# Inverting key lengths and output spreads on ScalarE by logarithm and exponential

## The chip, the cores and the metric

The kernel runs on one core of one Trainium2 chip. The metric is device time in microseconds (us); less is better. Engines are named as the profile names them: PE (TensorE, matrix products), DVE (VectorE), ACT (ScalarE), POOL (GpSimd), SP (SyncE, which here only starts transfers).

## The reference, cut to what matters

Two transformer-like blocks run one after the other on 256 frames of width 2048. The change touches one part of the second block, the RWKV-7 time mixing, at two places where a square root is inverted:

```python
kk = kk / jnp.maximum(jnp.sqrt(jnp.sum(kk * kk, axis=-1, keepdims=True)), 1e-12)   # key lengths
...
y = rwkv7_recurrence(rh, dh, kh, vh, -kk, kk * ah)
mu = jnp.mean(y, axis=-1, keepdims=True)
var = jnp.mean(jnp.square(y - mu), axis=-1, keepdims=True)
y = ((y - mu) * lax.rsqrt(var + LNX_EPS)).reshape(B, S, D)                         # output spreads
y = y * lnx_w.astype(f32) + lnx_b.astype(f32)
out = ((y + bonus) * g).astype(w_o.dtype) @ w_o
```

The sums run over the 64 channels of a head; there are 32 heads.

## The kernel before, in words

The program is a row of phases that share all engines. In most phases TensorE multiplies by weights that stream in from memory. Between the phase `rw_v` (values of the time mixing) and the phase `rw_o` (its output product) stands the recurrent stage: eight turns of a Python loop (`for i in range(8)`, written out in the program), each of which takes two pairs of heads, s = 0 and s = 1, as 128 x 256 tiles. Tiles of s = 0 appear in the profile under the name `g` and those of s = 1 under `a_scratch`; PSUM banks appear as `side` and `proj`.

Turn i does three things at once. It solves the triangular systems of turn i by doubling, in six levels (`for lv in range(6)`): at each level TensorE makes a product, ScalarE copies it out of PSUM (`PP`, L2170; its count is `rw_pc`), TensorE multiplies again (L2462), VectorE selects and transposes the result (L2496, L2694), and the next level starts. It prepares turn j = i + 1: gates, key lengths, decays. And it finishes turn fin = i - 1: means, spreads, scale, gate. After the levels comes `joint`, the products that carry the state (L2289 to L2393), which start with the systems of turn j.

The order on each engine is written out by hand in `rw_tensor`, `rw_scalar`, `rw_vector` and `rw_pool`; an engine takes its instructions strictly in that order, and semaphores hold one back until what it needs is there. Counts such as `pv(j, s)` are the value that a semaphore has reached when pair s of turn j is done.

What concerns the change. At level 1, after it copied `AK` out (L2125), ScalarE takes the roots of the key lengths of turn j (`lengths`, L2110) and then the roots of the output spreads of turn fin (`spreads`, L2141), and then the PP copies of level 2. POOL raises the key lengths to at least 1e-12 (`floor`, L2030). VectorE inverts them (L2540) and multiplies the keys (L2541), for s = 0 behind level 2 and for s = 1 at level 5. It inverts the spreads (L2616) for s = 0 ahead of the systems of the next turn (L2496, L2600) and for s = 1 after `read` (L2576), ahead of the scale and the gates (L2622 to L2636), the splitting of weights for the next turn (L258) and the keys of the next turn but one (L2514), on which ScalarE's squares (L2105) and gates (L2098) wait. The gates use a sigmoid, the decays (L2115 to L2120, levels 2 and 3) an exponential. ScalarE's function tables are loaded by an instruction of its own, ACT_TABLE_LOAD, which stands in the program ahead of the first activation that needs another table.

After turn 7 the outputs of that turn are finished by themselves (`centre(LAST)` to `split_low`), and `rw_o` can go on.

Of the kernel before, what the change touches and what calls it, by code (L numbers as in the profile page):

```python
# [21 lines left out]
ACT = mybir.ActivationFunctionType  # L22
ALU = mybir.AluOpType
# [5 lines left out]
S = 256  # L29
# [32 lines left out]
def two_block_kernel(nc, a, out, stop=6):  # L62
# [8 lines left out]
    with ExitStack() as ctx:  # L71
# [21 lines left out]
        def sb(name, shape, dt=F32):  # L93
            return ctx.enter_context(nc.sbuf_tensor(name, shape, dt))
# [11 lines left out]
        eps, eps_ln = sb("eps", [P, 1]), sb("eps_ln", [P, 1])  # L106
# [7 lines left out]
        q = [ctx.enter_context(nc.psum_tensor(f"side{i}", [P, 512], F32)) for i in range(6)]  # L114
# [4 lines left out]
        def sem(name):  # L119

            if name not in names:
                names[name] = ctx.enter_context(nc.semaphore(name))
            return names[name]
# [111 lines left out]
        def phase_done(eng, name):  # L235

            m_end = M0[name] + COUNT[name]
            eng.wait_ge(sem("proj_out0"), (m_end + 1) // 2)
            eng.wait_ge(sem("proj_out1"), m_end // 2)
# [1674 lines left out]
        RW_T, RW_C, RW_S = rw_layout()  # L1914
        chunks = lambda t: t.rearrange("p (c n) -> p c n", n=P)
        rng = lambda h: slice(64 * h, 64 * h + 64)
        LAST = 7
# [27 lines left out]
        def pv(j, s):  # L1945

            return 2 * j + s + 1

        def rw_begin(eng):

            phase_done(eng, "rw_v")

        def early(j, s):

            return (q[3 * s + 2][:, 0:S], q[3 * s + 2][:, S:2 * S]) if j == 0 else (ps[s][:, S:2 * S], ps[s][:, S:2 * S])
# [21 lines left out]
        def rw_pool(pool):  # L1977
            def load(j):
                for s in range(2):
                    if j:  # L1980
                        pool.wait_ge(sem("rw_rk"), pv(j - 1, s))
                        pool.wait_ge(sem("rw_rt"), pv(j - 1, s))
                        pool.wait_ge(sem("rw_kt"), pv(j - 1, s))
                    pool.dma_start(RW_T[s]["in"], spill_ap[0:2, 2 * j + s].rearrange("x p n -> p x n")).then_inc(sem(f"rw_in{s}"), 16)
# [10 lines left out]
            def clear_u():  # L1995
                for s in range(2):
                    o = pool.memset(RW_C[s]["U"], 0.0)
                o.then_inc(*once("rw_uz"))
# [24 lines left out]
                    pool.wait_ge(sem("rw_kk0"), pv(j, s))  # L2023
                    pool.tensor_tensor(t["in"][:, 1, :], t["in"][:, 1, :], t["t"], ALU.mult).then_inc(sem("rw_k1"), 1)

            def floor(j):
                for s in range(2):
                    t = RW_T[s]
                    pool.wait_ge(sem("rw_nrm"), pv(j, s))
                    pool.tensor_scalar(t["sq"], t["sq"], 1e-12, None, ALU.max).then_inc(sem("rw_max"), 1)  # L2030

            def decayed(j):
                for s in range(2):
# [13 lines left out]
            def ahead(t):  # L2047
                if t == 0:
                    pool.wait_ge(sem("xs_done"), 96)
                    pool.wait_ge(sem("lora_done"), 4)  # L2050
                    for x, w in enumerate(("rwkv_w2_2", "rwkv_a2_2")):
                        pool.dma_start(G[0:96, 2 + x, :], a[w][0][:, 0:S]).then_inc(sem("first_in"), 16)
                    for b in range(2):
                        pool.wait_ge(sem(f"spilled{b}"), 16 * 16)
                    load(0)
                    clear_u()
                    pool.wait_ge(sem("masks"), 1)
                    reset_t(0)
                if t == 3:
                    keys(0)  # L2060
                if t == 5:
                    floor(0)
                if t == 6:
                    decayed(0)
                if t == 8:
                    load_values(0)
                    load(1)
# [5 lines left out]
            for i in range(8):  # L2073
                j = i + 1
                mask(i, "AK", ALU.is_gt)
                if i < LAST:
                    keys(j)
                mask(i, "RB", ALU.is_ge)
                if i < LAST:
                    floor(j)  # L2080
                mask(i, "RK", ALU.is_ge)
                if i < LAST:
                    load_values(j)
                    decayed(j)
                    reset_t(j)
                    if j < LAST:
                        load(j + 1)

        def rw_scalar(act):
# [17 lines left out]
            def lengths(j):  # L2107
                for s in range(2):
                    act.wait_ge(sem("rw_ss"), pv(j, s))
                    act.activation(RW_T[s]["sq"], early(j, s)[0], ACT.Sqrt).then_inc(sem("rw_nrm"), 1)  # L2110

            def decays(j, s):
                t, s1 = RW_T[s], RW_S[s]["s1"][j % 2]
# [24 lines left out]
            def spreads(i):  # L2138
                for s in range(2):
                    act.wait_ge(sem("rw_var"), pv(i, s))  # L2140
                    act.activation(RW_C[s]["ysq"], q[3 * s][:, S:2 * S], ACT.Sqrt, scale=1.0 / 64, bias=eps_ln[:, 0:1])\  # L2141
                       .then_inc(sem("rw_sd"), 1)

            def high(i):
                for s in range(2):
# [18 lines left out]
            for i in range(8):  # L2164
                j, fin = i + 1, i - 1
# [55 lines left out]
        def rw_tensor(pe):  # L2221
# [22 lines left out]
            def gate(j, s):  # L2244
                slot = (UP0 + j) % 4
                flat = lambda w: w[slot][:, :, :].rearrange("p k n -> p (k n)")
                if j == 0:
                    pe.wait_ge(sem("w_lo"), UP0 + 1)
                pe.wait_ge(sem("rw_sd"), pv(j, s))
                o = q[3 * s][:, 0:S]  # L2250
                for k in range(2):
                    c = slice(512 + 256 * k + P * s, 512 + 256 * k + P * s + P)
                    pe.matmul(o, flat(wh)[:, c], LH[:, 2 + k, :], start=k == 0, stop=False)
                    pe.matmul(o, flat(wh)[:, c], LL[:, 2 + k, :], start=False, stop=False)
                    mm = pe.matmul(o, flat(wl)[:, c], LH[:, 2 + k, :], start=False, stop=k == 1)
                mm.then_inc(sem("w_used" if s else "rw_gp"), 1)
# [8 lines left out]
            def bonus(j):  # L2265
                for s in range(2):
                    pe.wait_ge(sem("rw_rk"), pv(j, s))
                    pe.wait_ge(sem("rw_nrm"), pv(j, s))
                    pe.matmul(early(j, s)[1], bones[:], RW_T[s]["t"], start=True, stop=True).then_inc(sem("rw_bs"), 1)

            def means(i):
# [135 lines left out]
            for i in range(8):  # L2407
                j, fin, par = i + 1, i - 1, i % 2
# [81 lines left out]
            spreads(LAST)  # L2490
            for s in range(2):
                gate(LAST, s)
            pe.wait_ge(sem("rw_sd"), pv(LAST, 1))

        def pred(dve, out_, mask, data):
            return dve.copy_predicated(out_, bc4(mask), data)  # L2496
# [1 line left out]
        def rw_vector(dve):  # L2498
            st = Steps(dve, "rw_dve")
# [37 lines left out]
            def removed(j, s):  # L2537
                t = RW_T[s]
                dve.wait_ge(sem("rw_max"), pv(j, s))
                st.need(st.do(dve.reciprocal(t["sq"], t["sq"])))  # L2540
                dve.tensor_tensor(t["kk"], t["kk"], t["sq"], ALU.mult).then_inc(sem("rw_kk"), 1)  # L2541

            def gate_out(i):
# [67 lines left out]
                    dve.wait_ge(sem("rw_yd"), pv(i, s))  # L2611
                    dve.tensor_tensor(RW_C[s]["ysq"], y, y, ALU.mult).then_inc(sem("rw_ysq"), 1)

            def inverse(i, s):
                dve.wait_ge(sem("rw_sd"), pv(i, s))
                return st.do(dve.reciprocal(RW_C[s]["ysq"], RW_C[s]["ysq"]))  # L2616

            def scaled(i, k):
                for s in range(2):
                    b = RW_C[s]  # L2620
                    st.need(k[s])
                    k.append(st.do(dve.tensor_tensor(b["y"][i % 2], b["y"][i % 2], b["ysq"], ALU.mult)))  # L2622
                return k

            def gated(i, k):
                for s in range(2):
                    y, d = RW_C[s]["y"][i % 2], RW_S[s]
                    st.need(k[2 + s])
                    dve.wait_ge(sem("rw_bon"), pv(i, s))
                    k.append(st.do(dve.scalar_tensor_tensor(out=y, in0=y, scalar=col("lnx_w", 2 * i + s), in1=d["bon"][i % 3],  # L2630
                                                            op0=ALU.mult, op1=ALU.add)))
                for s in range(2):
                    y = RW_C[s]["y"][i % 2]
                    st.need(k[4 + s])
                    dve.wait_ge(sem("rw_gc"), pv(i, s))
                    dve.scalar_tensor_tensor(out=y, in0=y, scalar=col("lnx_b", 2 * i + s), in1=RW_C[s]["gt"],  # L2636
                                             op0=ALU.add, op1=ALU.mult).then_inc(sem("rw_val"), 1)
# [34 lines left out]
            for i in range(8):  # L2672
                j, fin, par = i + 1, i - 1, i % 2
# [36 lines left out]
                    decayed(j, (1,))  # L2710
                if i > 1:
                    low(i - 2)
                kf = [inverse(fin, 0)] if i else []
                if i < LAST:
                    for s in range(2):
                        systems(j, s)
# [5 lines left out]
                if i < LAST:  # L2722
                    read(j)
                if i:
                    kf.append(inverse(fin, 1))
                    gated(fin, scaled(fin, kf))
                    split_low(dve, UP0 + fin + 4)
            low(LAST - 1)
            centre(LAST)
            kf = [inverse(LAST, s) for s in range(2)]  # L2730
            gate_out(LAST)
            gated(LAST, scaled(LAST, kf))
            low(LAST)
            split_low(dve, UP0 + LAST + 4)

# [354 lines left out]
```

## Time and profile before

| | |
|---|---|
| median of 3 runs | 3296.5 us (3288.22 to 3298.17) |
| span of the profiled execution (first to last instruction) | 3298.9 us |
| busy share PE, DVE, ACT, POOL | 96%, 69%, 46%, 11% |
| mean granted TensorE clock | 0.977 of full speed |

No separate device time was given for the profiled execution; its span stands 2.4 us above the median and 0.7 us above the slowest of the runs. Busy shares are means over phases with different limits. Matmuls are pipelined and their ends are modelled, so the busy share of PE says little in the recurrent stage, where most of its products are small. In a row of the timeline the first number is the start in us, the second the time from the first start to the last end of the instructions merged in it, and the bracket at the end is the idle time of the engine before it, with what ended it.

### The profile page before, as it was taken

To read this page: it belongs to the slowest core of one execution; us is meant where nothing else is said; L and a number is where in the kernel's file an instruction comes from. 1 tells how busy PE (TensorE), PEld (TensorE's weight loads), DVE (VectorE), ACT (ScalarE), POOL (GpSimd) and SP (SyncE) were. 2 spreads that over 40 slices of the span, in tenths; PEclk is the share of its full clock that TensorE was granted. 3 is DMA by queue.
4 is the path that set the end of the run, shared out by engine and by line. 5 is a ranking of instruction groups with operands and counts; after the bars stand their busy time and mean duration, and the time that the engine had idled before them with its cause. 6 is when DMAs were issued, how large, how long until landed. Compare 5 with 4: busy or idle time off the path is not lost.

```text
span 3298.9 us, 65109 instructions
## 1 busy us (share of the span) xinstructions
PE 3181.4 (96%) x23170; PEld 2740.8 (83%) x23170; DVE 2285.4 (69%) x3395; ACT 1505.1 (46%) x2119; POOL 365.1 (11%) x535
## 2 busy tenths in 40 slices
PE   7999999889999999999999999999999999999998
PEld 6887778877887887888888888888778888888887
DVE  6657756688777897776766667766666767666675
ACT  5543444466635555443434434444444434444443
POOL 2001023110033442200000000200002000000002
PEclk9999989989999999999999999999999999999999
DMA  6654446456762110666666666676436666666664
GB/s 194 167 154 112 134 127 179 137 146 176 209 189 69 35 41 26 192 183 189 181 188 181 189 186 186 175 188 185 126 103 173 183 191 187 187 185 186 185 190 141
DMA packets 1001281, 524.25 MB, mean 159 GB/s; under 512 B 25750, under 2 KB 996396, under 8 KB 1000620
## 3 DMA queue, kind: packets, MB, share of 16 engines
q1 hardware_dynamic: 995756, 507.99, 54.6%
q0 software_dynamic: 4560, 13.05, 1.2%
q8 instruction: 107, 1.75, 0.2%
q10 hardware_dynamic: 816, 1.11, 0.1%
q14 instruction: 42, 0.34, 0.0%
HBM read 513.69 MB, written 8.39 MB: 158 GB/s over the span
## 4 chain that ended last, share of the span: by engine, by line
PE 83%; DVE 8%; issue 4%; ACT 4%; POOL 1%; DMA 0%; ACTq 0%; DVEq 0%; POOLq 0%; SPq 0%
PE proj L303 49%; PE proj L305 25%; DVE w_low L258 1%; ACT w_high L271 1%; PE side L2308 1%; DVE g L315 1%; DVE w_low L274 1%; PE side L829 1%; PE side L538 0%; PE side L2289 0%; ACT w_high L252 0%; PE side L537 0%; PE side L2421 0%; DVE g L2755 0%; DVE g L2759 0%
## 5 line engine op out<-in xcount | busy, mean ns | idle before, releaser
L303 PE MATMUL proj<-b_pair,w_high 128*128 128x512 f32 x3872 | 1385.5, 402 | 26.4 <-DVE g L315 11.4
L303 PE MATMUL proj<-a_pair,w_high 128*128 128x512 f32 x3664 | 1300.9, 400 | 37.0 <-DVE a_pair L1746 10.2
L274 DVE TENSOR_TENSOR w_low<-w_raw,w_high 128x1024 fp32r<-128x1024 f32 x688 | 838.1, 1225 | 408.1 <-ACT w_high L271 404.7
L305 PE MATMUL proj<-b_pair,w_low 128*128 128x256 f32 x3872 | 1088.9, 281 | 0.0
L305 PE MATMUL proj<-a_pair,w_low 128*128 128x256 f32 x3664 | 1030.0, 281 | 0.0
L271 ACT ACTIVATE w_high<-w_raw 128x1024 fp32r<-128x1024 f32 x696 | 732.4, 1058 | 534.6 <-PE proj L305 529.4
L303 PEld LDWEIGHTS proj<-b_pair,w_high 128*128 128x128 f32 x3872 | 735.3, 190 | 212.8 <-issue 17.4
L303 PEld LDWEIGHTS proj<-a_pair,w_high 128*128 128x128 f32 x3664 | 692.6, 189 | 208.7 <-issue 19.6
L305 PEld LDWEIGHTS proj<-b_pair,w_low 128*128 128x128 f32 x3872 | 738.5, 191 | 0.2
L305 PEld LDWEIGHTS proj<-a_pair,w_low 128*128 128x128 f32 x3664 | 696.4, 190 | 0.1
L258 DVE TENSOR_TENSOR w_low<-w_raw,w_high 128x1024 fp32r<-128x1024 f32 x276 | 348.4, 1270 | 248.1 <-ACT w_high L252 241.9
L252 ACT ACTIVATE w_high<-w_raw 128x1024 fp32r<-128x1024 f32 x264 | 277.8, 1057 | 375.2 <-PE proj L305 364.3
L315 DVE TENSOR_REDUCE g<-proj 128x256 f32<-128x512 f32 (+3 forms) x293 | 200.0, 683 | 0.0
L367 POOL MEMSET g<- 128x256 f32 x5 | 1.6, 313 | 1346.6 <-DVE x_resid L341 1346.6
L2744 ACT ACTIVATE a_pair<-g 128x256 f32 x64 | 26.7, 417 | 191.2 <-DVE g L2759 191.2
L2744 ACT ACTIVATE b_pair<-g 128x256 f32 x64 | 26.7, 417 | 190.7 <-DVE g L2759 190.7
L368 POOL TENSOR_TENSOR g<-x_resid 128x256 f32 (+1 forms) x79 | 52.2, 660 | 287.6 <-DVE x_resid L341 287.6
L341 DVE TENSOR_TENSOR x_resid<-proj,x_resid 128x256 f32 (+1 forms) x176 | 74.7, 424 | 6.0
L339 DVE TENSOR_TENSOR x_resid<-proj,x_resid 128x256 f32 (+1 forms) x176 | 73.4, 417 | 6.9 <-PE proj L305 6.9
L372 POOL TENSOR_TENSOR g<-g 128x256 f32<-128x256 f32 x79 | 76.3, 966 | 7.8
L2761 DVE TENSOR_TENSOR a_pair<-g,a_pair 128x256 f32 (+1 forms) x64 | 27.2, 426 | 46.1 <-ACT a_pair L2744 46.1
L2761 DVE TENSOR_TENSOR b_pair<-g,b_pair 128x256 f32 (+1 forms) x64 | 27.2, 425 | 46.1 <-ACT b_pair L2744 46.1
(574 smaller groups left out, 2674.8 us busy)
## 6 DMA issues: line engine op xcount, KB each, us to landing
w_raw<-in_mlp_w_up_dram SPq DMA_DIRECT2D x256, 512.0 KB, 4.3
w_raw<-in_mlp_w_down_dram SPq DMA_DIRECT2D x256, 512.0 KB, 3.9
w_raw<-in_w_in_dram SPq DMA_DIRECT2D x112, 512.0 KB, 3.9
w_raw<-in_rwkv_w_rkv_dram SPq DMA_DIRECT2D x96, 512.0 KB, 4.2
w_raw<-in_w_kvf_dram SPq DMA_DIRECT2D x64, 512.0 KB, 4.1
w_raw<-in_w_out_dram SPq DMA_DIRECT2D x32, 512.0 KB, 3.9
w_raw<-in_rwkv_w_o_dram SPq DMA_DIRECT2D x32, 512.0 KB, 4.0
w_raw<-in_fox_w_q_dram SPq DMA_DIRECT2D x32, 512.0 KB, 4.1
```

Of the source, the lines that this page charges most:

```text
L252: act.activation(wh[slot][:], raw[slot][:], ACT.Copy).then_inc(sem("w_hi"), 1)
L258: dve.tensor_tensor(wl[slot][:], raw[slot][:], wh[slot][:].bitcast(F32), ALU.subtract).then_inc(sem("w_lo"), 1)
L271: eng.activation(wh[slot][:], raw[slot][:], ACT.Copy).then_inc(sem("w_hi"), 1)
L274: eng.tensor_tensor(wl[slot][:], raw[slot][:], wh[slot][:].bitcast(F32), ALU.subtract)\
L303: pe.matmul(ps[bank][:, :].rearrange("p (a n) -> p a n", a=2), wh[slot][:, k, :], pair[:, :, kk, :], start=kk == 0, stop=False)
L305: mm = pe.matmul(ps[bank][:, 0:S], wl[slot][:, k, :], pair[:, 0, kk, :], start=False, stop=kk == KT - 1)
L315: return dve.tensor_reduce(dst, ps[bank][0:parts, :].rearrange("p (a n) -> p n a", a=2), AXX, ALU.add)
L339: eng.tensor_tensor(tile(X, t), ps[bank][:, 0:S], tile(X, t), ALU.add).then_inc(sem("half_out"), 1)
L341: eng.tensor_tensor(tile(X, t), ps[bank][:, S:2 * S], tile(X, t), ALU.add).then_inc(sem(f"proj_out{bank}"), 1)
L372: pool.tensor_tensor(acc, acc, sq, ALU.add).then_inc(sem("sum_acc"), 1)
L2744: act.activation(tile(hi, t), sqr, ACT.Copy).then_inc(sem("hid_hi"), 1)
L2761: dve.tensor_tensor(tile(lo, t), sqr, tile(hi, t).bitcast(F32), ALU.subtract).then_inc(sem("hid_done"), 1)
```

## The change

ScalarE no longer takes roots in the recurrent stage. It takes the logarithm of the squared length (or of the variance), and then the exponential of -0.5 times that, which is the inverse root. VectorE's reciprocals go: four in a turn (two for the key lengths, two for the spreads). POOL's `max(., 1e-12)` on the length becomes `min(., 1e12)` on its inverse, behind the exponential. Each of the two semaphores now counts four to a turn instead of two: `logged` is its value after a logarithm, `rooted` its value after an exponential. TensorE's waits (they only keep a PSUM bank from being written too early) go by `logged`, POOL's and VectorE's by `rooted`.

```diff
-            def floor(j):
+            def ceiling(j):
                 for s in range(2):
                     t = RW_T[s]
-                    pool.wait_ge(sem("rw_nrm"), pv(j, s))
-                    pool.tensor_scalar(t["sq"], t["sq"], 1e-12, None, ALU.max).then_inc(sem("rw_max"), 1)
+                    pool.wait_ge(sem("rw_nrm"), rooted(j, s))
+                    pool.tensor_scalar(t["sq"], t["sq"], 1e12, None, ALU.min).then_inc(sem("rw_max"), 1)
...
             def lengths(j):
                 for s in range(2):
                     act.wait_ge(sem("rw_ss"), pv(j, s))
-                    act.activation(RW_T[s]["sq"], early(j, s)[0], ACT.Sqrt).then_inc(sem("rw_nrm"), 1)
+                    act.activation(RW_T[s]["sq"], early(j, s)[0], ACT.Ln).then_inc(sem("rw_nrm"), 1)
+                for s in range(2):
+                    act.wait_ge(sem("rw_nrm"), logged(j, s))
+                    act.activation(RW_T[s]["sq"], RW_T[s]["sq"], ACT.Exp, scale=-0.5).then_inc(sem("rw_nrm"), 1)
...
             def spreads(i):
                 for s in range(2):
                     act.wait_ge(sem("rw_var"), pv(i, s))
-                    act.activation(RW_C[s]["ysq"], q[3 * s][:, S:2 * S], ACT.Sqrt, scale=1.0 / 64, bias=eps_ln[:, 0:1])\
+                    act.activation(RW_C[s]["ysq"], q[3 * s][:, S:2 * S], ACT.Ln, scale=1.0 / 64, bias=eps_ln[:, 0:1])\
                        .then_inc(sem("rw_sd"), 1)
+                for s in range(2):
+                    act.wait_ge(sem("rw_sd"), logged(i, s))
+                    act.activation(RW_C[s]["ysq"], RW_C[s]["ysq"], ACT.Exp, scale=-0.5).then_inc(sem("rw_sd"), 1)
...
             def removed(j, s):
                 t = RW_T[s]
                 dve.wait_ge(sem("rw_max"), pv(j, s))
-                st.need(st.do(dve.reciprocal(t["sq"], t["sq"])))
                 dve.tensor_tensor(t["kk"], t["kk"], t["sq"], ALU.mult).then_inc(sem("rw_kk"), 1)
...
-            def inverse(i, s):
-                dve.wait_ge(sem("rw_sd"), pv(i, s))
-                return st.do(dve.reciprocal(RW_C[s]["ysq"], RW_C[s]["ysq"]))
-
-            def scaled(i, k):
+            def scaled(i):
+                k = []
                 for s in range(2):
                     b = RW_C[s]
-                    st.need(k[s])
+                    dve.wait_ge(sem("rw_sd"), rooted(i, s))
                     k.append(st.do(dve.tensor_tensor(b["y"][i % 2], b["y"][i % 2], b["ysq"], ALU.mult)))
                 return k
...
-                kf = [inverse(fin, 0)] if i else []
                 if i < LAST:
                     for s in range(2):
                         systems(j, s)
...
                 if i:
-                    kf.append(inverse(fin, 1))
-                    gated(fin, scaled(fin, kf))
+                    gated(fin, scaled(fin))
                     split_low(dve, UP0 + fin + 4)
```

On ScalarE, level 1 of a turn (any of turns 1 to 6) reads before as follows; L2125 and L2170 are the copies of AK and of the next level's PP, L2110 the key lengths, L2141 the spreads, L2115 the first decay:

```order
L2125 ACTIVATE g<-side 128x512 [waits rw_part] x2
L2110 ACT_TABLE_LOAD
L2110 ACTIVATE g<-proj 128x256 [waits rw_ss]
L2110 ACTIVATE a_scratch<-proj 128x256 [waits rw_ss]
L2141 ACTIVATE g<-side,eps_ln 128x256 [waits rw_var]
L2141 ACTIVATE a_scratch<-side,eps_ln 128x256 [waits rw_var]
L2170 ACTIVATE g<-side 128x128 [waits rw_p] x2
...
L2115 ACT_TABLE_LOAD
L2115 ACTIVATE rw_states<-g 128x1 [waits rw_cm]
```

After the change the same place reads (L2118 and L2152 are the logarithms, L2121 and L2156 the exponentials, L2184 the PP copies, L2126 the first decay):

```order
L2118 ACT_TABLE_LOAD
L2118 ACTIVATE g<-proj 128x256 [waits rw_ss]
L2118 ACTIVATE a_scratch<-proj 128x256 [waits rw_ss]
L2121 ACT_TABLE_LOAD
L2121 ACTIVATE g<-g 128x256 [waits rw_nrm]
L2152 ACT_TABLE_LOAD
L2152 ACTIVATE g<-side,eps_ln 128x256 [waits rw_var]
L2156 ACT_TABLE_LOAD
L2156 ACTIVATE g<-g 128x256 [waits rw_sd]
L2156 ACTIVATE a_scratch<-a_scratch 128x256 [waits rw_sd]
L2184 ACTIVATE g<-side 128x128 [waits rw_p] x2
L2126 ACTIVATE rw_states<-g 128x1 [waits rw_cm]
```

Between the copies of AK and those of PP stand four loads and eight activations where there were one and four (the fence skips three rows that repeat their neighbour's form for s = 1 and the copies ahead of L2126); the load ahead of the first decay is gone, since the exponential's table is then in place.

On VectorE, the end of a turn before, from the keys of s = 1 at level 5 to the scale of the state (L2720):

```order
L2540 RECIPROCAL a_scratch<-a_scratch 128x256 [waits rw_max]
L2541 TENSOR_TENSOR a_scratch<-a_scratch 128x256 [waits rw_dve]
...
L2701 COPY a_scratch<-side 64x4x64 [waits rw_g]
...
L2642 TENSOR_TENSOR b_pair<-a_scratch,b_pair 128x256 [waits rw_hi]
L2616 RECIPROCAL g<-g 128x256 [waits rw_sd]
L2496 COPY_PREDICATED g<-m_blk,side 128x128 [waits rw_t0,rw_mn]
```

and after:

```order
L2554 TENSOR_TENSOR a_scratch<-a_scratch 128x256 [waits rw_max]
...
L2711 COPY a_scratch<-side 64x4x64 [waits rw_g]
...
L2652 TENSOR_TENSOR b_pair<-a_scratch,b_pair 128x256 [waits rw_hi]
L2510 COPY_PREDICATED g<-m_blk,side 128x128 [waits rw_t0,rw_mn]
L2510 COPY_PREDICATED g<-m_blk,side 128x128
```

Both reciprocals are gone and nothing else moved there.

## Rows read from the trace of the kernel before

**Rows 1.** Busy time by engine, recurrent stage: PE, PEld, DVE, ACT, POOL, PEclk, DMA, GB/s

```profile
1006.83:1315.78 308.95, 293.24 (x6837) 248.24 (x6836) 254.19 (x570) 179.42 (x459) 121.84 (x173) 0.96 0.12 35
```

**Rows 2.** Groups of instructions, one of four alike on VectorE: busy us, mean ns, idle before

```profile
L2540 DVE RECIPROCAL a_scratch<-a_scratch 128x256 f32<-128x256 f32 x8 | 14.0, 1752 | 0.2
```

**Rows 3.** Timeline of ScalarE, turn 3 from level 1, and later turns' PP copies

```profile
1166.32 0.60 ACT L2125 ACTIVATE g<-side 128x512 f32<-128x512 f32 x1 [0.27 <-PE side L2308]
1166.93 1.28 ACT L2110 ACT_TABLE_LOAD   x1
1168.23 0.38 ACT L2110 ACTIVATE g<-proj 128x256 f32<-128x256 f32 x1
...
1169.48 0.47 ACT L2170 ACTIVATE g<-side 128x128 f32<-128x128 f32 x2
...
1173.39 0.40 ACT L2117 ACTIVATE g<-g 128x256 f32<-128x256 f32 x1
1173.69 0.40 ACT L2118 ACTIVATE g<-g 128x256 f32<-128x256 f32 x1
...
1174.31 0.42 ACT L2170 ACTIVATE g<-side 128x128 f32<-128x128 f32 x2
...
1206.32 0.46 ACT L2170 ACTIVATE g<-side 128x128 f32<-128x128 f32 x2
...
1245.36 0.46 ACT L2170 ACTIVATE g<-side 128x128 f32<-128x128 f32 x2
```

**Rows 4.** Timeline of PE, turn 3: second products of levels 2 and 3

```profile
1170.56 0.75 PE L2462 MATMUL side<-g 32*32 32x32 f32 x64
...
1175.08 0.75 PE L2462 MATMUL side<-g 32*32 32x32 f32 x64
```

**Rows 5.** Timeline of ScalarE, first block: an exponential, then a logarithm

```profile
77.64 0.94 ACT L952 ACTIVATE a_scratch<-a_scratch 128x384 f32<-128x384 f32 x2
78.59 1.28 ACT L956 ACT_TABLE_LOAD   x1
```

**Rows 6.** Timeline of VectorE, end of turn 3

```profile
1180.92 1.75 DVE L2540 RECIPROCAL a_scratch<-a_scratch 128x256 f32<-128x256 f32 x1
...
1183.84 0.41 DVE L2701 COPY g<-side 64x256 f32<-64x256 f32 x1
...
1187.44 1.74 DVE L2616 RECIPROCAL g<-g 128x256 f32<-128x256 f32 x1
...
1190.53 0.56 DVE L2720 TENSOR_SCALAR rw_states<-side,rw_states 128x64 f32<-128x64 f32 x2
```

**Rows 7.** Timeline of PE, end of turn 3

```profile
1183.29 0.66 PE L2336 MATMUL side<-g 128*128 128x64 f32 x4
1184.77 1.13 PE L2289 MATMUL side<-g 128*128 128x128 f32 x8 [0.82 <-POOL g L2041]
...
1190.89 0.43 PE L2382 MATMUL side<-g 128*128 128x64 f32 x2 [0.25 <-DVE rw_states L2720]
```

**Rows 8.** Chain of waits from turn 2 into turn 3: start, us, what

```profile
1155.92 1.75 DVE a_scratch L2616
...
1164.32 1.12 PE side L2308 x4
```

**Rows 9.** Timeline of PE: two of ten idle stretches outside the recurrent stage

```profile
581.73 0.77 PE L303 MATMUL proj<-a_pair,w_high 128*128 128x512 f32 x1 [5.03 <-DVE a_pair L400]
...
801.32 0.50 PE L303 MATMUL proj<-a_pair,w_high 128*128 128x512 f32 x1 [2.97 <-DVE a_pair L1727]
```

**Rows 10.** Busy time by engine: behind the first of rows 9, and in turn 4

```profile
581.73:586.60 4.87, 4.87 (x15) 4.19 (x16) 2.20 (x2) 0.76 (x1) 0.00 (x0) 0.50 0.38 115
1221.50:1228.30 6.80, 6.67 (x84) 6.19 (x88) 5.16 (x8) 1.04 (x3) 3.27 (x5) 0.50 0.01 2
```

**Rows 11.** Timeline of PE: turn 7, and the first product behind the stage

```profile
1274.33 0.86 PE L2421 MATMUL side<-g 32*32 32x32 f32 x48 [0.58 <-DVE g L2496]
...
1315.78 0.50 PE L303 MATMUL proj<-b_pair,w_high 128*128 128x512 f32 x1 [1.22 <-DVE b_pair L2642]
```

More of the change, by code:

```diff
@@ L1947, in pv, with logged, rooted @@
             return 2 * j + s + 1
+        def logged(j, s):
+            return 4 * j + s + 1
+        def rooted(j, s):
+            return 4 * j + s + 3
         def rw_begin(eng):
@@ L2061, in ahead @@
                 if t == 5:
-                    floor(0)
+                    ceiling(0)
                 if t == 6:
@@ L2079, in rw_pool @@
                 if i < LAST:
-                    floor(j)
+                    ceiling(j)
                 mask(i, "RK", ALU.is_ge)
@@ L2248, in gate @@
                     pe.wait_ge(sem("w_lo"), UP0 + 1)
-                pe.wait_ge(sem("rw_sd"), pv(j, s))
+                pe.wait_ge(sem("rw_sd"), logged(j, s))
                 o = q[3 * s][:, 0:S]
@@ L2267, in bonus @@
                     pe.wait_ge(sem("rw_rk"), pv(j, s))
-                    pe.wait_ge(sem("rw_nrm"), pv(j, s))
+                    pe.wait_ge(sem("rw_nrm"), logged(j, s))
                     pe.matmul(early(j, s)[1], bones[:], RW_T[s]["t"], start=True, stop=True).then_inc(sem("rw_bs"), 1)
@@ L2492, in rw_tensor @@
                 gate(LAST, s)
-            pe.wait_ge(sem("rw_sd"), pv(LAST, 1))
+            pe.wait_ge(sem("rw_sd"), logged(LAST, 1))
         def pred(dve, out_, mask, data):
@@ L2627, in gated @@
                     y, d = RW_C[s]["y"][i % 2], RW_S[s]
-                    st.need(k[2 + s])
+                    st.need(k[s])
                     dve.wait_ge(sem("rw_bon"), pv(i, s))
@@ L2633, in gated @@
                     y = RW_C[s]["y"][i % 2]
-                    st.need(k[4 + s])
+                    st.need(k[2 + s])
                     dve.wait_ge(sem("rw_gc"), pv(i, s))
@@ L2729, in rw_vector @@
             centre(LAST)
-            kf = [inverse(LAST, s) for s in range(2)]
             gate_out(LAST)
-            gated(LAST, scaled(LAST, kf))
+            gated(LAST, scaled(LAST))
             low(LAST)
```

## The prediction

> **What bounds the kernel now.** I read the busy time of the recurrent stage first. The stage lasts 308.95 us, PE is marked busy for 293.24 of them and VectorE for 254.19 [rows 1], so no share alone says which is late; the order in time has to. In the timelines of the engines a turn shows three kinds of place.
>
> At levels 1 to 3 PE is the last, but ScalarE is close behind it. In turn 3 ScalarE copies AK (1166.32), loads a table (1166.93 to 1168.21), takes two key lengths and two spreads and then copies PP at 1169.48 without a pause, until 1169.95 [rows 3]. PE, busy with the products of level 2 until then, uses that copy at 1170.56 [rows 4]. So ScalarE has 0.6 us to spare there. At level 3 PP is copied until 1174.73 and used at 1175.08 [rows 3, 4], 0.35 us to spare.
>
> At the end of the turn VectorE is the last. Its reciprocal at 1180.92 puts off its copy at 1183.84, and POOL's product that waits for the keys of s = 1; PE sits idle 0.82 us until POOL is through, at 1184.77. The reciprocal at 1187.44 puts off the scale of the state at 1190.53, and PE waits 0.25 us more at 1190.89 [rows 6, 7].
>
> From one turn to the next the chain of waits goes from the reciprocal at 1155.92, over the scale, the gates, a weight split and the keys, to ScalarE's table load for the gates at 1162.04 [rows 8] and from there to PE. But only the last 0.35 us or so of that is PE's loss: its own products would keep it until about 1163.97, where it goes on at 1164.32.
>
> **The change part by part.** The sum is a difference, worked out on the profiled execution (span 3298.9 us) and laid on the median of the runs, 3296.5, which is 2.4 us lower.
>
> *Removed on VectorE:* 32 reciprocals of about 1.75 us [rows 2], 56 us of busy time. What they are worth depends on where they stand. Those behind level 2 stand in a wait of VectorE for PE: nothing. Those at level 5 and ahead of the systems are on the path. Without the first, VectorE is ready for its copy 1.75 us earlier, and is then held by the product of level 5, which makes it about 0.8 us earlier; POOL is then not last, and PE goes on from its product at 1183.29 without the 0.82 us. Without the second the scale of the state comes ahead of PE's need, and the 0.25 us go too. Together 1.1 us in each of turns 1 to 6; turn 0, which has no spreads to finish, gains 0.8. The fourth, ahead of the gates, gives the 0.35 us at the next turn's level 1. The bounds of the turn's gain are 0, if another wait is late by as much, and the 3.5 us of the two reciprocals on the path; I take 1.45, since PE's own waits in the rows can't give back more.
>
> *Added on ScalarE at level 1 of turns 1 to 6.* Before, one load and four activations lie between the start of the load (1166.93) and PP (1169.48): 2.55 us. After, the program has four loads there, of 1.28 us each, and eight activations. The logarithm is taken at the cost of the root it replaces (same tile, same operands). The exponential of a 128x256 tile takes 0.40 us and the next starts after 0.30 [rows 3]. A load starts when the activation ahead of it has ended, so each pair costs its spacing plus about 0.1: 0.66 and 0.75 for the logarithms, 0.70 each for the exponentials. Sum 4 x 1.29 + 2.81 = 7.97 us, 5.4 more than before. Of this 0.6 fall into ScalarE's spare time, but the copy of AK also comes 0.35 earlier by the gain above while PE does as well, so that PE's product of level 2 comes about 4.9 us later than PE could start it. The load ahead of the decays goes (1.28 us at level 2), which gives back little: from L2462 of level 2 to that of level 3 PE has 4.52 us of work of its own [rows 4]. The 0.2 us that it waited for VectorE in there go.
>
> That this stall is given back nowhere in the turn follows from the order: PE's next instruction is the one that waits, its products of level 2 are done, and POOL's masks and VectorE's selections of levels 2 and 3 hang on it.
>
> A turn of 1 to 6 becomes 4.9 - 0.2 - 1.45 = 3.25 us longer; six give 19.5. Turn 0 has only the key lengths at level 1: 2.0 us more, hidden since VectorE's select there is late for another reason (it waits for POOL's keys), so only its gain of 0.8 counts. Turn 7 gains the 0.6 that PE waits for VectorE [rows 11] and loses about 0.9 at level 1 (one load and two activations, with 1.2 to spare). Behind turn 7 two reciprocals in a row (3.4 us) give way to a load, exposed, and two activations (2.0): 1.2 to 1.4 us earlier, and PE waits 1.22 us there [rows 11]: -1.2. The sum without the clock is 19.5 - 0.8 + 0.3 - 1.2 = +17.8 us.
>
> On what a load costs, the Trainium skill (ScalarE: Activation LUTs, What ACT_TABLE_LOAD costs) says a switch is 1283 ns of load and some 1380 ns of drain. The trace agrees on the load but not on the drain: the root follows its load's start by 1.30 us, with the copy ahead of it ended 0.01 us before [rows 3]. By the page the three more loads would cost 4.1 us more in each turn, and the sum 25 us more.
>
> *The clock.* PE will stand idle about 4.9 us at level 2 of each of six turns. Outside the stage the trace of before has ten idle stretches of PE of 2.97 to 8.90 us behind running products; behind every one, the granted clock is 0.5 (1.2 GHz) for several us, also behind the shortest, at 801.32 [rows 9], and for 4.9 us behind the one of 5.03 us [rows 10]. Behind the stretch of 2.27 us at 796.72 [rows 9] it stays at 2.4 GHz. What half a clock costs in this stage can be read from turn 4, whose end runs at 0.5 [rows 10]: from PP to PP it is 1245.36 - 1206.32 = 39.04 us, where the turn before it took 36.84 [rows 3], 2.2 us more. I take 2.2 us for each of six turns: +13. Its bounds are nothing, and half of the 6.8 us that such a stretch lasts, 3.4 a turn or 20 in all; PE is the bound at levels 2 and 3, so the true value may lie above 2.2, and the half clock that two of these turns had before at their end may go or stay.
>
> Sum: +17.8 + 13.2 = +31 us; 3296.5 + 31 = 3327.5.
>
> **Rivals.** (a) *The clock stays up*, or it falls in the new stretch instead of at the turns' ends: +17.8, some 3314 us. For it: two of the turns were at half clock at their end anyway. Against: ten of ten stretches.
>
> (b) *Faster: logarithm and exponential share one table.* Then level 1 has one load and eight activations, 4.1 us instead of 2.55, of which 0.6 are covered: PE loses 0.9, and the turn, 0.9 - 0.2 - 1.45, gets 0.75 us shorter. With the tail and turn 0 that gives some 7 us less, 3289.5. It decides below a lateness of about 1.6 us at level 1. Against it stands the program's order, with a load at every change, and the trace of before: in the first block a logarithm follows an exponential, and a load of 1.28 us stands between them [rows 5]. The Trainium skill speaks for this rival (ScalarE: Activation LUTs, Table sets: an ln and then an exp cost one load, since a set holds both); the trace disagrees, for the tables that this program picks.
>
> (c) *No gain at the ends of the turns, and longer half clocks:* POOL's products, which VectorE slows, take the place of the reciprocal as the last wait, 1.1 us a turn lost, and each half clock costs 3.4: 31 + 6.6 + 7 = 45, 3341 us. For it: POOL had only some 1 us to spare. Against: PE's wait for POOL ends with the instruction that the reciprocal held up.
>
> **How the numbers follow.** The forecast has 0.73, (a) 0.16, (c) 0.07, (b) 0.04. The forecast's own range is 3318 to 3336; (a) adds the lower side down to 3307 and (c) the upper up to 3341. About 0.3%, 10 us, is what a measurement of this kernel can tell from no change: (a) and (c) lie above that bound of 3306.4 with nearly all of their weight, so slower has 0.93, within 0.3% 0.04, faster 0.03.
>
> **What would show it.** In the profile after: five loads a turn on ScalarE, four of them between the copies of AK and of PP; the first L2462-like product of level 2 with an idle time of about 4.9 us before it, ended by ScalarE; PE waiting for neither POOL at the systems nor VectorE at the state; the granted clock at 0.5 in levels 2 and 3 of turns 1 to 6; turns of some 42 us instead of 36.84. It would be wrong if the exponential followed the logarithm without a load, if the clock stayed at 1.0 behind those stretches, or if VectorE, not ScalarE, ended the stall.

## The result, and the profile after

The changed kernel is slower: 3313.52 us (median of 7 runs, 3300.12 to 3319.44) against 3298.17 us (7 runs, 3288.22 to 3305.22) for the kernel before on the same chip. The ratio is 1.0049, with a 95% interval of 1.0035 to 1.0062; that is 12 to 20 us, and 15.3 us by the medians. The forecast had 31.

The profiled execution of after is its fastest run (3300.12 us, span 3298.5), so its span equals that of before although the stage in which the change lies became longer. Runs of one kernel differ by up to 20 us, and the work outside the stage was some 18 us shorter in this one. The comparison therefore goes by the stage itself, from its first PP copy (1007.90 before, 997.40 after) to ScalarE's first instruction on what `rw_o` puts out (L426; 1320.85 and 1327.96): 312.95 us before, 330.56 after, +17.6 us.

A word on the numbering: the prediction and the groups of rows call a turn within the stage by one less than the loop's counter i where they say turn 2, 3 or 4; "turn 3" of [rows 3, 4, 6, 7] is i = 4. From here on the counter i is used.

The page of after begins with busy time, share of the span and number of instructions of each engine:

```profile
PE 3164.0 (96%) x23170; PEld 2737.4 (83%) x23170; DVE 2229.1 (68%) x3363; ACT 1536.8 (47%) x2167; POOL 362.9 (11%) x535
```

VectorE is busy 56 us less than before (2285.4), ScalarE 32 us more (1505.1). The stage as one window of after, in the columns of [rows 1], shows the same: VectorE's 206.53 stand where before's window, of slightly different ends, had 254.19, and the clock is 0.94 where it was 0.96.

```profile
997.40:1327.96 330.56, 295.99 (x6800) 252.48 (x6800) 206.53 (x545) 211.38 (x507) 119.01 (x174) 0.94 0.12 34
```

The chain of waits of after, at level 1 and 2 of i = 4 (start, us, what), is the place that [rows 3, 4] showed of before:

```profile
1160.45 1.74 PE side L2322 x8
1162.22 0.60 ACT g L2136
1162.83 1.28 ACT L2118
1164.13 0.38 ACT g L2118
1164.51 0.28 ACT a_scratch L2118
1164.80 1.28 ACT L2121
1166.10 0.42 ACT g L2121
1166.51 0.31 ACT a_scratch L2121
1166.84 1.28 ACT L2152
1168.13 0.47 ACT g L2152
1168.60 0.37 ACT a_scratch L2152
1168.99 1.28 ACT L2156
1170.28 0.42 ACT g L2156
1170.70 0.30 ACT a_scratch L2156
1171.22 0.84 PE side L2476 x51
```

and the copy of PP that PE waits for, on the timeline of ScalarE:

```profile
1170.91 0.42 ACT L2184 ACTIVATE g<-side 128x128 f32<-128x128 f32 x2
```

The entries of 1.28 us without a tile's name are the table loads: four, with two activations behind each. From the first load (1162.83) to the copy of PP (1170.91) it is 8.08 us; before it was 2.55. The timeline of PE in after shows what that does to the product that uses the copy, and to the two products that waited at the end of the turn before:

```profile
1171.22 0.84 PE L2476 MATMUL side<-g 32*32 32x32 f32 x64 [4.69 <-ACT g L2184]
...
1185.47 1.11 PE L2303 MATMUL side<-g 128*128 128x128 f32 x8
...
1191.25 0.43 PE L2396 MATMUL side<-g 128*128 128x64 f32 x2
```

The first waits 4.69 us for ScalarE, and so in each of the six turns i = 1 to 6. The second stands where [rows 7] had 0.82 us of waiting for POOL, the third where it had 0.25 us of waiting for VectorE; both brackets are gone. The timeline of VectorE in after has the reason: the keys' multiplication starts behind the product of level 5 with no reciprocal between, and the scale of the state follows the transposes directly ([rows 6] had 1.75 us and 1.74 us of reciprocals at these places).

```profile
1181.71 0.88 DVE L2581 SCALAR_TENSOR_TENSOR g<-g 64x256 f32<-64x256 f32 x2
1182.61 0.42 DVE L2554 TENSOR_TENSOR a_scratch<-a_scratch 128x256 f32<-128x256 f32 x1
...
1190.19 0.56 DVE L2729 TENSOR_SCALAR rw_states<-side,rw_states 128x64 f32<-128x64 f32 x2
```

The waits of PE in the stage, summed (us in all, times, longest), are of after

```profile
PE side L2476 <- ACT g L2184: 29.5, 8, 4.7
PE side L2294 <- DVE g L2625: 1.4, 1, 1.4
```

and of before

```profile
PE side L2289 <- POOL g L2041: 5.7, 7, 0.8
PE side L2421 <- DVE g L2496: 3.3, 3, 1.5
PE side L2280 <- DVE g L2612: 1.4, 1, 1.4
PE proj L303 <- DVE b_pair L2642: 1.2, 1, 1.2
PE side L2382 <- DVE rw_states L2720: 0.8, 3, 0.3
```

One wait took the place of several. The wait ahead of `rw_o` (1.22 in [rows 11]) is gone too.

The clock behind the new wait, in the windows of after (columns of [rows 1]; the clock is the third number from the end):

```profile
1171.70:1175.10 3.40, 3.40 (x102) 3.03 (x90) 1.73 (x5) 2.87 (x11) 2.86 (x4) 0.50 0.02 5
1250.20:1257.00 6.80, 4.17 (x135) 3.74 (x136) 1.73 (x5) 5.95 (x18) 2.86 (x4) 0.50 0.01 2
```

It falls to 0.50 (1.2 GHz) in all six turns: in five of them within 0.7 us of the end of the wait, for 3.4 us; in the last it falls within the wait already and lasts 6.8. A stretch at this level is called a half clock below. Before had in this stage four half clocks of 6.8 us each (from 1033.8, 1108.9, 1221.5 and 1293.2; the third is the second line of [rows 10]), three of them at the end of i = 0, 2 and 5, each beginning within 0.15 us of the end of PE's wait for POOL there; these three are gone, and the one in i = 7 is now 10.2 us long, with one of 3.4 us behind it. The times of the copies of PP of level 2 (starts of the copies, one to a turn) give the turns: 36.02, 39.07, 36.83, 36.84 and 39.04 us from i = 1 to i = 6 before, and 40.71, 40.72, 40.72, 40.78 and 40.83 after.

### The profile page after: what moved, and what is told of

Same layout as the page of the kernel before. It is cut to its first block, busy times and chain, and to the rows that moved or that the text cites. A ratio compares the mean times of both kernels' runs of the same rounds, so it can differ in the third digit from the quotient of the medians.

```text
span 3298.5 us, 65125 instructions
## 1 busy us (share of the span) xinstructions
PE 3164.0 (96%) x23170; PEld 2737.4 (83%) x23170; DVE 2229.1 (68%) x3363; ACT 1536.8 (47%) x2167; POOL 362.9 (11%) x535
## 3 DMA queue, kind: packets, MB, share of 16 engines
q8 instruction: 107, 1.75, 0.2%
## 4 chain that ended last, share of the span: by engine, by line
PE 85%; DVE 6%; ACT 5%; issue 3%; POOL 0%; DMA 0%; ACTq 0%; DVEq 0%; SPq 0%; POOLq 0%
PE proj L303 49%; PE proj L305 25%; DVE w_low L258 1%; PE side L2322 1%; ACT w_high L271 1%; DVE g L315 1%; PE side L829 1%; DVE w_low L274 1%; PE side L2476 1%; PE side L2435 1%; PE side L538 0%; PE side L2303 0%; ACT w_high L252 0%; PE side L537 0%; DVE g L2762 0%
## 5 line engine op out<-in xcount | busy, mean ns | idle before, releaser
L303 PE MATMUL proj<-a_pair,w_high 128*128 128x512 f32 x3664 | 1289.6, 397 | 37.1 <-DVE a_pair L1746 10.2
L252 ACT ACTIVATE w_high<-w_raw 128x1024 fp32r<-128x1024 f32 x264 | 277.6, 1057 | 368.9 <-PE proj L305 359.1
L2510 DVE COPY_PREDICATED g<-m_blk,side 128x128 f32<-128x128 uint8 x96 | 26.1, 288 | 79.6 <-PE side L2476 72.4
```

The costliest lines, as they stand in the source:

```text
L252: act.activation(wh[slot][:], raw[slot][:], ACT.Copy).then_inc(sem("w_hi"), 1)
L303: pe.matmul(ps[bank][:, :].rearrange("p (a n) -> p a n", a=2), wh[slot][:, k, :], pair[:, :, kk, :], start=kk == 0, stop=False)
```

## The experiments

All are timed against before in the same session; where a kernel was run once, the text says so, and only its trace is read. The diffs show the core of each edit. Turns are from one copy of PP of level 2 to the next.

**What the reciprocals were worth.** Two kernels made from before. In the first all four reciprocals of a turn go (the diff shows the core; the waits that they held pass to the multiplications):

```diff
-                    act.activation(RW_T[s]["sq"], early(j, s)[0], ACT.Sqrt).then_inc(sem("rw_nrm"), 1)
+                    act.activation(RW_T[s]["sq"], early(j, s)[0], ACT.Sqrt, scale=1e-10).then_inc(sem("rw_nrm"), 1)
...
-                st.need(st.do(dve.reciprocal(t["sq"], t["sq"])))
...
-                return st.do(dve.reciprocal(RW_C[s]["ysq"], RW_C[s]["ysq"]))
```

> The kernel before with its roots on ScalarE, but without VectorE's four reciprocals a turn (the division by the length and by the spread is left out, the roots are multiplied on instead, the length's with a small factor). It shows what VectorE's relief alone is worth. By the prediction's terms: no wait of PE for POOL at the systems nor for VectorE at the state, 1.45 us a turn, a turn of about 35.4 us, some 11 us in all, ratio 0.9965. If the reciprocals were covered by other waits: no change, ratio 1.000, turn 36.8.

Measured: 3271.37 against 3292.71 us, ratio 0.9936 (0.9922 to 0.9950). The copies of PP of two turns that follow each other, on ScalarE's timeline of this kernel:

```profile
1151.98 0.46 ACT L2170 ACTIVATE g<-side 128x128 f32<-128x128 f32 x2
...
1186.98 0.46 ACT L2170 ACTIVATE g<-side 128x128 f32<-128x128 f32 x2
```

They stand 35.00 us apart, 1.83 us less than the undisturbed turn of before (36.83 to 36.84), and PE waits for nobody between 1030 and 1250. So VectorE's relief is worth 1.83 us a turn, more than the 1.45 that were expected. The stage is 293.81 us, 19.1 less than before: six times 1.83 is 11.0, and the rest is for the most part the half clocks at the ends of turns, which don't appear either (only 3.4 us at 1015.1 and 6.8 us at 1267.7 are left). In the second kernel only the keys' reciprocals go (the root of the lengths is made small as in the first):

```diff
-                st.need(st.do(dve.reciprocal(t["sq"], t["sq"])))
                 dve.tensor_tensor(t["kk"], t["kk"], t["sq"], ALU.mult).then_inc(sem("rw_kk"), 1)
```

> The kernel before, with only the two reciprocals of the key lengths left out (the division by the length is replaced by a product with a small root); those of the spreads stay. If the one at level 5 is what PE waits for at the systems and the state: both waits go, a turn takes 35.7 to 36.0 us of the 36.84, and the rest of the 1.83 us that all four are worth belongs to the spreads. If the spreads' reciprocals carry the gain: the turn stays above 36.5 us.

One run: 3270.44 us, beside a median of 3290.31 for before. From i = 2 on its turns are 35.55 to 35.58 us (copies at 1152.21 and 1187.79), a little below the range that was expected. Of the 1.83 us, the keys' two reciprocals hold 1.27 and the spreads' two 0.56. Both waits at the end of the turn are gone with the keys' reciprocals alone, as PE's timeline shows:

```profile
1166.52 1.11 PE L2289 MATMUL side<-g 128*128 128x128 f32 x8
...
1172.35 0.43 PE L2382 MATMUL side<-g 128*128 128x64 f32 x2
```

These two products start 14.31 and 20.14 us behind the copy of PP, where in before they start 15.29 and 21.41 us behind it ([rows 3, 7]). So all of the 1.27 us is won at the systems (0.98) and at the state (0.29 more). The stage, 295.30 us, is 17.7 us shorter: the half clocks at the ends of turns go with the keys' reciprocals already. The clock of this kernel over i = 1 to 6 is 1.00:

```profile
1030.00:1270.00 240.00, 237.28 (x5918) 200.35 (x5914) 191.01 (x472) 152.61 (x392) 105.24 (x150) 1.00 0.13 36
```

**What the loads cost.** After, with the logarithms replaced by exponentials, so that level 1 needs one table:

```diff
-                    act.activation(RW_T[s]["sq"], early(j, s)[0], ACT.Ln).then_inc(sem("rw_nrm"), 1)
+                    act.activation(RW_T[s]["sq"], early(j, s)[0], ACT.Exp, scale=-1e-9).then_inc(sem("rw_nrm"), 1)
...
-                    act.activation(RW_T[s]["sq"], RW_T[s]["sq"], ACT.Exp, scale=-0.5).then_inc(sem("rw_nrm"), 1)
+                    act.activation(RW_T[s]["sq"], RW_T[s]["sq"], ACT.Exp, scale=-6.0).then_inc(sem("rw_nrm"), 1)
...
-                    act.activation(RW_C[s]["ysq"], q[3 * s][:, S:2 * S], ACT.Ln, scale=1.0 / 64, bias=eps_ln[:, 0:1])\
+                    act.activation(RW_C[s]["ysq"], q[3 * s][:, S:2 * S], ACT.Exp, scale=-1.0 / 64, bias=eps_ln[:, 0:1])\
```

> The changed kernel with an exponential in the place of each logarithm (the inverse roots are not computed), so that all eight activations of level 1 need one table: one load there, the same activations, waits and order otherwise. If the loads make the stall: about 0.8 us of it stay, a turn takes about 36.1 us, ratio about 0.997 to 0.998. If the activations make it: the stall stays above 3 us and the turn near 40 us.

Measured: 3264.71 us, ratio 0.9922 (0.9909 to 0.9934), a turn of 35.17 us; the wait that stays and the turn are both shorter than expected. Its timeline of ScalarE and that of PE, at level 1 and 2 of one turn:

```profile
1148.86 1.28 ACT L2118 ACT_TABLE_LOAD   x1
...
1152.64 0.45 ACT L2184 ACTIVATE g<-side 128x128 f32<-128x128 f32 x2
```

```profile
1152.98 0.75 PE L2476 MATMUL side<-g 32*32 32x32 f32 x64 [0.42 <-ACT g L2184]
```

With one load and the same eight activations PE waits 0.42 us instead of 4.69. The three further loads hold 4.27 us of each turn's wait (3 x 1.28, and 0.14 for each that the activations ahead and behind overlap less). No half clock follows a wait of 0.42. The eight activations by themselves cost little (35.17 us a turn, where the kernel without reciprocals and with four activations takes 35.00): this is rival (b) made true, and the whole loss of after is in the loads and in what follows from them.

**What the clock costs.** After, with PE kept busy in the wait: in turns 1 to 6 the products of `bt` and `rt`, the last that PE makes at level 2 before it waits, are made three times.

```diff
-                    for c in range(2):
+                    for c in list(range(2)) * (3 if left == "bt" and 0 < i < LAST else 1):
```

> The changed kernel, but PE runs its products of level 2 three times over in turns 1 to 6 (3.9 us of repeated work with the same result, within the stretch in which it waits for ScalarE). ScalarE's order and loads are as in the changed kernel. If the half clock behind the stretch costs time: the granted clock stays at 1.0 there, the next stretch of 4.52 us of PE's work is not stretched to 5.54, a turn takes about 39.5 us instead of 40.75, ratio about 1.002 to 1.003. If it costs nothing on the path: the turn stays at 40.75.

Measured: 3299.68 us, ratio 1.0024 (1.0013 to 1.0035). PE's timeline and a window over levels 2 and 3:

```profile
1173.59 0.75 PE L2476 MATMUL side<-g 32*32 32x32 f32 x64 [1.24 <-ACT g L2184]
```

```profile
1173.00:1180.00 7.00, 6.41 (x245) 5.49 (x245) 3.35 (x11) 6.15 (x23) 4.14 (x6) 1.00 0.02 5
```

PE still gets its copy when ScalarE has it, but 3.4 us of the wait are filled with work, and the clock stays at 1.00 (2.4 GHz) in all six turns, which take 39.44 to 39.54 us where after has 40.71 to 40.83. The half clock behind the wait costs about 1.28 us a turn, 7.7 in six. What is left of the turn agrees with the price of the loads found apart: 35.17 us with one table and 4.27 for the three further loads are 39.44.

**The loads at the same place, but fewer.** After, with the four exponentials put behind the four logarithms at level 1, so that two loads stand there instead of four:

```diff
+            def length_roots(j):
                 for s in range(2):
                     act.wait_ge(sem("rw_nrm"), logged(j, s))
...
+            def spread_roots(i):
...
                         if i:
                             spreads(fin)
+                        if i < LAST:
+                            length_roots(j)
+                        if i:
+                            spread_roots(fin)
```

> Both logarithms (lengths and spreads) first, then both exponentials: two table loads at level 1 instead of four, the same eight activations. If the loads make the stall: it falls from 4.69 us to about 2.0 us a turn (two loads of 1.28 us less), PE keeps its full clock behind a stretch that short, a turn takes about 36.9 us (changed kernel 40.75, kernel before 36.84), and the whole comes out at 0.997 to 0.999 of the kernel before. If the number of activations and their waits on each other made it, the stall stays near 4.7 us and the ratio near 1.005.

Measured: 3284.11 against 3292.71 us, ratio 0.9982 (0.9973 to 0.9991). PE's wait is as expected:

```profile
1154.51 0.75 PE L2486 MATMUL side<-g 32*32 32x32 f32 x64 [1.85 <-ACT g L2189]
```

The clock is not. Two windows of this kernel, of the same length and 1.3 to 1.4 us behind the end of that wait, in i = 3 and i = 4:

```profile
1119.30:1122.70 3.40, 3.40 (x139) 2.74 (x137) 1.00 (x3) 2.83 (x11) 2.77 (x4) 1.00 0.02 5
1155.80:1159.20 3.40, 3.40 (x73) 2.75 (x72) 1.01 (x3) 1.92 (x9) 2.24 (x4) 0.50 0.02 5
```

PE did 139 products in the first and 73 in the second. In four of the six turns the clock falls, though all six waits are of 1.84 or 1.85 us. A turn with the half clock takes 38.02 to 38.05 us, one without 36.61: 1.4 us more. That the clock would stay up behind so short a wait was a miss, and why it does so in two of the six is not known. The same kernel with `bt` and `rt` made twice in these turns fills the wait:

```diff
-                    for c in range(2):
+                    for c in list(range(2)) * (2 if left == "bt" and 0 < i < LAST else 1):
```

> Both logarithms first, then both exponentials, with PE's products of level 2 run twice (1.9 us of repeated work in its wait of 1.85 us). If the half clock that four of six turns of that order had comes from this wait: the clock stays at 1.0 in all six, and all take the 36.6 us of the two undisturbed ones, not 38.0. If it has another cause, some turns stay at 38.0.

One run: 3276.29 us. The clock is 1.00 in the six turns and each takes 36.60 to 36.66 us; the stage is 302.06 us long, where it is 308.28 in the run without the doubled products.

**The loads at another place.** After, with all four logarithms left at level 1, the exponentials of the lengths moved to level 2, ahead of the decays that need the same table, and those of the spreads to the joint, ahead of ScalarE's splitting of weights (L252):

```diff
                         if i < LAST:
+                            length_roots(j)
                             decays(j, 0)
...
                         if i:
+                            spread_roots(fin)
                             split_high(act, UP0 + fin + 4)
```

> The changed kernel with its exponentials moved: only the four logarithms stay at level 1 (one table load, as before the change), the key lengths' two exponentials stand ahead of the decays at level 2, where a load for the exponential stood before, the spreads' two in the products that carry the state. Three loads a turn, all where the kernel before had them. If the stall was the loads at level 1: PE does not wait there, VectorE's relief is kept (35.01 us a turn without reciprocals), two activations more at level 2 cost 0 to 0.7 us, a turn takes 35.0 to 35.7 us and the ratio is 0.993 to 0.996, below both kernels. If eight activations a turn are too many for ScalarE wherever they stand: PE waits over 1.5 us at level 3 and the turn is above 36.5 us.

Measured: 3269.0 against 3290.31 us, ratio 0.9926 (0.9904 to 0.9947): this version leaves nothing of the computation out, and it beats both kernels. ScalarE's timeline:

```profile
1148.80 1.28 ACT L2118 ACT_TABLE_LOAD   x1
...
1151.35 0.46 ACT L2189 ACTIVATE g<-side 128x128 f32<-128x128 f32 x2
...
1153.76 1.28 ACT L2123 ACT_TABLE_LOAD   x1
...
1156.79 0.41 ACT L2189 ACTIVATE g<-side 128x128 f32<-128x128 f32 x2
```

Level 1 has one load and four activations again (2.55 us from the load to the copy of PP, as in [rows 3]), and the exponential's load stands at level 2, where the decays' load stood before. PE waits for nobody between 1030 and 1250, and a turn takes 35.17 us. It has three loads to a turn (level 1, level 2, the gates), as the grouped version has (two at level 1, and the gates), and the same 2155 instructions on ScalarE. What differs is where they stand: one load and the exponentials have left level 1. The joint, with the spreads' exponentials, has no load, since the table of level 2 is still in place.

## Why the prediction was right, and where it was not

**The wait at level 1** came as worked out: 8.08 us for the section against 7.97, and 4.69 us of PE's waiting against 4.9. The rows of the root and of the exponential, with one load of 1.28 us per change of table, were enough. The experiment with one table shows that the loads make it.

On the price of a load, the Trainium skill (ScalarE: Activation LUTs, What ACT_TABLE_LOAD costs) adds a drain of some 1380 ns to the 1283 of the load. The chain of after disagrees four times in a turn: each load starts 0.01 to 0.02 us behind the activation ahead of it, and the next activation starts 1.29 to 1.30 us behind the load's start. The Trainium skill (ScalarE: Activation LUTs, Table sets) says too that a logarithm and then an exponential cost one load, since a set holds both; here a load stands between them each time (1164.80, 1168.99). Had that rule held, after would have run like the experiment with one table.

**VectorE's relief** was put at 1.45 us a turn, and 0.2 at levels 2 and 3; it is 1.83. The working took the two waits of [rows 7] and 0.35 us of the next level 1. It put the 0.25 us at the state down to the spreads' reciprocal at 1187.44; but the kernel that keeps that reciprocal has no wait there, so the keys' reciprocal at level 5 made it too. The keys hold 1.27 us where 0.82 was put down to them, the spreads 0.56 where 0.25 and 0.35 were. The brackets of idle time are too small for this, by 0.16 us at the systems: without a wait PE starts the product at the systems 0.16 us before the end that the profile models for the one ahead of it (in the kernel without the keys' reciprocals), and a bracket counts from that end.

**Turn 0 and the tail.** In turn 0 the longer section was to be hidden. It shows: PE waits 1.13 us for ScalarE, and the 1.55 us that it waited for VectorE one level on have gone. The wait ahead of `rw_o` went, as forecast, and PE waits only 0.27 us for ScalarE in i = 7, where 0.9 was forecast. Yet from the copy of PP of level 2 in i = 7 to the end of the stage it is 40.87 us after and 40.93 before, where 1.2 less was forecast: the half clocks there are 13.6 us long instead of 6.8. The kernel with PE kept busy has the same instructions there as after, and half clocks of 10.2 us: it takes 39.39 us (from 1285.68 to 1325.07). So 3.4 us more of half clock cost 1.48 us and ate the gain.

**The clock is the step that failed.** It was put at six times 2.2 us, +13.2, on top of a sum without it of +17.8. The stage grew by 17.6. Two things were wrong. The first is the price: 2.2 us is what a half clock of 6.8 us at the end of a turn costs in before, while behind the new wait it lasts 3.4 us in five turns of six and costs 1.28. The experiment with PE kept busy measured it. The second is that the forecast left the half clocks of before standing: it said that those of two turns may go or stay, and gave that no price, though its own sum took away the waits at which they began. They went from i = 0, 2 and 5, at 2.2 us each (read in i = 2 and 5, taken for i = 0 too), 6.6 together; the 6 x 1.28 = 7.7 that came in their place are nearly the same. So the time, below the forecast's own range, is that of rival (a), 3314, by the second of its two ways ("it falls in the new stretch instead of at the turns' ends"), which had 0.16. The argument "ten of ten stretches" was right that the clock would fall here, and said nothing of what it would cost net. It is no rule either. The shortest of the ten, 2.97 us at 801.32 in before, stands in after too, and there the clock behind it is 1.00:

```profile
797.85 0.50 PE L303 MATMUL proj<-a_pair,w_high 128*128 128x512 f32 x1 [2.95 <-DVE a_pair L1727]
```

```profile
797.85:802.85 5.00, 5.00 (x29) 4.39 (x30) 3.62 (x6) 1.86 (x3) 0.00 (x0) 1.00 0.79 214
```

That the sum without the clock, +17.8, meets the +17.6 is luck. With PE kept busy, so without a half clock in the turns 1 to 6, the stage takes 321.54 us, +8.6: the sum was 9.2 too high (6.6 of it the half clocks of before that went), and the half clocks that after has beyond that kernel's are worth 9.0.

The growth of the stage by stretches, in us:

| part of the stage | forecast without clock | measured, clock included |
|---|---|---|
| start to the PP of i = 1 (turn 0, first wait) | +3.90 | +1.70 |
| PP of i = 1 to PP of i = 6 | +16.25 | +15.96 |
| PP of i = 6 to PP of i = 7 | -1.15 | +0.01 |
| PP of i = 7 to the end of the stage | -1.20 | -0.06 |
| sum | +17.80 | +17.61 |

The left column is the prediction's terms laid on these places: 4.9 - 0.2 for the wait at the end of each of the first six stretches, -1.45 for the relief in the last six, -0.8 for turn 0, +0.9 - 0.6 for i = 7 and -1.2 for the tail. The second row comes out of the runs like this: a turn with a full clock is 39.47 us in the experiment with PE kept busy and was 36.84 before, 5 x 2.63 = 13.15; the first of the five took only 36.02 before, which adds 0.82; the half clocks add 5 x 1.28 = 6.40, and those at the ends of i = 2 and 5 go, 4.44 (39.07 and 39.04 against 36.83 and 36.84): +15.93. In the first row the half clock of i = 0 goes. In the last two a half clock eats the relief: with PE kept busy these stretches are 33.51 us (34.56 before) and 39.39 us, that is -1.05 and -1.54.

**Rows that the prediction lacked.** It cites [rows 8] for a table load at 1162.04 and [rows 9] for a wait of 2.27 us at 796.72 without a half clock, and neither group shows them. They are, on the timeline of ScalarE of before

```profile
1162.04 1.28 ACT L2098 ACT_TABLE_LOAD   x1
```

on that of PE of before

```profile
796.72 0.47 PE L303 MATMUL proj<-a_pair,w_high 128*128 128x512 f32 x1 [2.27 <-DVE a_pair L1727]
```

and as a window of before, at clock 1.00:

```profile
796.72:801.30 4.58, 1.63 (x8) 1.18 (x8) 4.32 (x6) 4.09 (x6) 0.00 (x0) 1.00 0.40 117
```

**The other rivals.** (b) was refuted by the loads between logarithm and exponential. (c) named POOL as the next to be late at the end of a turn: PE waits for POOL nowhere in the stage of after, and without the reciprocals the turn gains more than forecast, not less.

**Open.** Why the half clock is now 3.4 us long and now 6.8 or 10.2; why the same wait is followed by it at one time and not at another (1.85 us in four turns and not in two, 2.97 us in before and not in after); and why the work outside the stage differs by some 18 us between two profiled runs.

## What to carry to other kernels

A function table's load is paid where it stands: of the same three loads to a turn, two at level 1 with all eight activations cost 1.85 us of PE's waiting and in most turns a half clock; with one of the two at level 2 and the exponentials moved, where ScalarE has time, PE does not wait. So when an operation is moved to an engine with spare time, read the spare time of the place, here 0.6 us, and not the engine's busy share of 46%; and look for the place in the order where it is free. When a change makes a wait, count what it takes away from the clock against the half clocks that were there already.

## What the runs showed of the hardware that was not expected

- A half clock can come with a short wait of PE: three of seven waits of 0.81 to 0.83 us in before, four of six of 1.85 us in the grouped version. Waits of 2.27 us (before) and 2.95 us (after) outside the stage had none.
- A half clock of 3.4 us costs 1.28 to 1.4 us in these turns, one of 6.8 us costs 2.2; work at half the rate for all of that time would cost 1.7 and 3.4.
- Taking away waits of 0.82 and 0.25 us also took away half clocks of 6.8 us at the ends of turns: without any reciprocal the stage gained 19.1 us, where the turns' own gain is 11.0.
